# Context tokens ahead of image tokens at the start of latent layer 0, and pooled projections moved into the linear attention of latent layer 1

## The chip, the core and the metric

The kernel runs on one core of one Trainium2 chip. The metric is the device time of one execution in microseconds (us). Below, PE is TensorE, DVE is VectorE, ACT is ScalarE, POOL is GpSimd and SP is SyncE, as in the profile.

## The reference

The program is two transformer blocks in a row, in float32, on 512 image tokens and 256 context tokens of width 1024. The first block ends in a layer of 16 experts and a norm. The second block has two layers, called the latent layers 0 and 1 in the kernel; each has three branches (latent attention, a multi-scale pooling over the tokens, a gated linear attention) that a gated merge adds up. Cut to what the change touches:

```python
def second_block(x, c, ctx, c_ctx, mod_w, mod_b, pre_norm, ...):
    xc = ctx                                   # raw context tokens, not an output of the first block
    for l in range(DEPTH_2):                   # two latent layers
        ...
        x, xc = trunk_layer(x, xc, mod, mod_c, ...)
    return x

def pool_branch(zz, pool_w, pool_scale):
    pooled = multiscale_pool(zz['pool_x']).reshape(B, L, len(POOL_WINDOWS), POOL_GROUP)   # 4 groups of 128
    mixed = jnp.einsum('blgi,gio->blgo', pooled, pool_w).reshape(B, L, POOL_WIDTH)
    return mixed * pool_scale * jax.nn.silu(zz['pool_gate'])
```

Every layer starts with an rms norm and a modulation (a gain and a shift, others for context than for image) and then projects all tokens: `gla_q`, `gla_k`, `gla_v`, the small decay and key columns, and later the rest, `pool_x` among them. In layer 1 only the image tokens go on to an output, but the context still gives keys, values and states.

## The kernel before, in words

**One hand-written order per engine.** There is no scheduler. Each engine has a function that issues its instructions in a fixed order, and semaphores tie the engines together. What stands behind a waiting instruction on the same engine waits too, its DMA issues included.

**Weights.** `stream_plan` lists all weight tiles (1024 x 128, 0.5 MB) in the order of use. SP loads them into a ring of four slots of 1 MB, two tiles each. A float32 product is made of three passes with a high and a low part: ACT copies a tile's high part (`high()`), POOL subtracts it for the low part (`low()`), both into `weight_parts`, which holds two tiles. So the split of tile n+2 can't start before PE is done with tile n. `evac(..., ahead=True)` first issues that next `high()` and then copies the tile's result from PSUM.

**Tokens.** The normed tokens are in `hidden` as 8 blocks of 128 features by 768 tokens (256 context, then 512 image). DVE scales a block, ACT adds the shift and copies its high part (`hidden_high`), DVE subtracts for `hidden_low`. `project_tile` makes 128 output columns for the tokens with 8 blocks x 3 passes; `project_fresh` does it for two tiles block by block while the blocks come in; `project_tokens` makes the four `gv` tiles with tokens as rows.

**The handover from the experts to layer 0.** The last pair of experts ends with `exp_down`: sixteen steps (e, k), k outermost, in PE's order. Then ACT writes the high part `eYhi` of the experts' output, DVE the low part `eYlo`, PE combines both into the image tokens, DVE adds them to `residual`, ACT squares them, PE sums the squares ("stat", 64 products), ACT and DVE make the inverse root, PE spreads it over the partitions, and the first tiles `gq` start. `keep_warm` products, whose results nobody reads, stand in PE's gaps. The nine tiles of layer 0 that come first are `gq` 0 and 1, `gk` 0 and 1, `gv` 0 to 3, and `small`, each for all 768 tokens.

**Layer 1.** Its linear attention works through six chunks of 128 tokens, of which four (2 to 5) have an output: PE makes A, then a filler tile, then Y, and then `keep_warm(7)`, while ACT and DVE make the operands of the next chunk. Ahead of the chunks PE transposes the keys (KT), ACT copies them out, and the state updates (U) follow. After the latent attention come the pooled projections `px` 0 to 3 (four tiles on the image tokens), the pooling itself (groups 0 and 1 on POOL, 2 and 3 on DVE), the gates of the merge and its branch products. The gates of the latent attention (`mGate`) and of the pooling (into `YP`) were spilled to DRAM earlier and are reloaded here by two DMAs of 1 MB on ACT's queue; a table of counts for the pooling is loaded on POOL's queue.

Of the kernel before, what the change touches and what calls it, by code (L numbers as in the profile page):

```python
# [19 lines left out]
P = 128  # L20
D = 1024
KT = D // P
CTX, SEQ = 256, 512
TOK = CTX + SEQ
# [12 lines left out]
IMG = ((CTX, SEQ),)  # L37
CLAMP = 1280.0
# [16 lines left out]
def stream_plan():  # L55
# [42 lines left out]
    for l in LAYERS:  # L98
# [3 lines left out]
        out += cols(w, (l,), ("gq", l), B2["gq"], 2) + cols(w, (l,), ("gk", l), B2["gk"], 2)  # L102
        out += rhs(w, (l,), ("gv", l), B2["gv"], 512)

# [4 lines left out]
        out.append((("small", l), w, (l,), None, small))  # L109
# [6 lines left out]
        out += fill[0:12] + mq + fill[12:]  # L116
# [4 lines left out]
        for g in range(4):  # L121
            out += cols(w, (l,), ("px", l, g), B2["px"] + g * P, 1)
# [119 lines left out]
FILLERS = 13  # L242
POOL_ADDS = 5
# [33 lines left out]
def program(nc, dram, scratch, out):  # L277
# [19 lines left out]
    with ExitStack() as ctx:  # L297
# [389 lines left out]
        def _(pe):  # L687
# [100 lines left out]
            def project_tokens(tiles, name):  # L788

                ps = []  # L790
                for i, tile in enumerate(tiles):
                    hi, lo = weight_parts(*tile)
                    for j in range(2):
                        k = 2 * i + j
                        for t in range(TT):
                            if k == 0 and t % 2 == 0:
                                ps.append(group(*name, t // 2))
                            for n, (w, h) in enumerate(part_products(split(hi, a=2), split(lo, a=2))):
                                ins = mm(ps[t // 2][:, (t % 2) * 512:(t % 2 + 1) * 512],
                                         h[:, k, t * P:(t + 1) * P], w[:, j, :],  # L800
                                         k == 0 and n == 0, k == KT - 1 and n == 2)
                                if j == 0 and t == 0 and n == 0:
                                    refill(ins)
# [529 lines left out]
            def pair(tag, named, j, following):  # L1333
# [38 lines left out]
                def transposed(e, k):  # L1372
                    if (e, k) == (0, 0):
                        pe.wait_ge(*E.next("hidden_first"))
                    if (e, k) == (0, 4):
                        pe.wait_ge(*E.taken(tag, "HF"))

# [44 lines left out]
            for q in range(4):  # L1422
# [6 lines left out]
                ins.then_inc(psum_full, 1)  # L1429
            ps = group("stat", ("pre", 0))  # L1430
# [3 lines left out]
            keep_warm(5)  # L1434
            pe.wait_ge(*E.next("rstd_ready"))
            spread(("pre", 0), 0, range(TT))

            for l in LAYERS:
# [14 lines left out]
                keep_warm(9)  # L1453
                project_fresh([(("gq", l), t) for t in range(2)], [("gq", l, t) for t in range(2)], own)
                for t in range(2):
                    project_tile((("gk", l), t), ("gk", l, t), ALL)
                project_tokens([(("gv", l), i) for i in range(4)], ("gv", l))
                project_tile(("small", l), ("small", l), ALL)
# [20 lines left out]

                for i in range(FILL_DECAYS[l]):  # L1480
# [3 lines left out]
                if l == 1:  # L1484
                    keep_warm(6)
# [33 lines left out]
                for c in OWN_CHUNKS[l]:  # L1519
                    QI, QS, KS, QZ = gChunk(c % 2)  # L1520
                    if l == 1 and c > 2:
                        keep_warm(7)
# [27 lines left out]
                    ins.then_inc(psum_full, 1)  # L1550
                keep_warm(8)
# [75 lines left out]
                for g in range(4):  # L1627
                    project_tile((("px", l, g), 0), ("px", l, g), own)
# [28 lines left out]
        def _(act):  # L1657
# [68 lines left out]
            def token_evac(name, dst):  # L1726
# [1511 lines left out]
```

## Time and profile before

| | |
|---|---|
| median of three runs | 2940.76 us (2940.03 to 2942.37) |
| the profiled execution | 2940.52 us |
| its span in the trace | 2938.6 us |
| PE busy in the span | 2803.2 us (95%) |
| DVE, ACT, POOL busy | 1038.2, 898.5, 614.9 us |
| chain that ended last, by engine | PE 79%, DMA 8%, DVE 6%, ACT 4% |
| granted clock of PE, mean | 0.983 |

The profiled execution lies 1.9 us above its span, which is what lies around the traced program. Busy time is summed over the whole span. The chain is followed back from the last instruction, at each step to what released it. Granted clock 1.00 is the higher of PE's two levels (2.4 GHz), 0.50 the lower (1.2 GHz); values between are stretches with both.

### The profile page before, as it was taken

The numbers are of one execution on the slowest core, as the hardware profiler recorded it, in microseconds if no ns is written. First come the engines' busy times: TensorE is split into PE (matmuls) and PEld (weight loads), VectorE is DVE, ScalarE is ACT, GpSimd is POOL, SyncE is SP. The second block draws the span as 40 slices with busy tenths as digits, with TensorE's granted clock in tenths as the row PEclk, the third lists the DMA queues.
The fourth block names the chain that finished last, engine by engine and source line by source line (L and its number), as shares of the span: only waits on it lengthen the run. The fifth ranks groups of instructions, "written<-read, shape, count | busy, mean of one in ns | idle before, by whom it ended". The sixth has DMA issues, their size and how long they took to land.

```text
span 2938.6 us, 37519 instructions
## 1 busy us (share of the span) xinstructions
PE 2803.2 (95%) x15438; PEld 2097.7 (71%) x15438; DVE 1038.2 (35%) x1481; ACT 898.5 (31%) x1365; POOL 614.9 (21%) x295
## 2 busy tenths in 40 slices
PE   6999899999989999999999999999998999999998
PEld 4857777788744333338899567999997878577886
DVE  3436503411341111113375543411135076645114
ACT  5222533422331111104333244211134333344223
POOL 1302031144310000002221002322222241005443
PEclk9999999999999999999999999999998999999999
DMA  6243031122389999992122002111132231003222
GB/s 257 72 197 155 1 137 80 44 100 98 131 333 422 422 422 422 422 421 108 74 76 94 20 1 94 65 65 58 58 115 115 72 109 67 29 4 133 97 90 101
DMA packets 65217, 424.72 MB, mean 145 GB/s; under 512 B 6897, under 2 KB 6897, under 8 KB 18737
## 3 DMA queue, kind: packets, MB, share of 16 engines
q1 hardware_dynamic: 52992, 378.56, 32.8%
q0 software_dynamic: 3664, 24.67, 2.2%
q10 hardware_dynamic: 8416, 19.40, 1.8%
q8 instruction: 111, 1.82, 0.3%
q14 instruction: 34, 0.27, 0.0%
HBM read 405.56 MB, written 17.04 MB: 144 GB/s over the span
## 4 chain that ended last, share of the span: by engine, by line
PE 79%; DMA 8%; DVE 6%; ACT 4%; issue 2%; POOL 1%; SPq 0%; ACTq 0%; DVEq 0%; POOLq 0%
PE psum L700 76%; DMA ring<-in_weights 5%; PE psum L703 3%; DMA late_slots<-in_weights 2%; DVE small L2291 1%; ACT arena L1778 1%; ACT arena L1756 1%; ACT hidden_high L1747 0%; DVE arena L2749 0%; POOL weight_parts L3000 0%; DVE merged_low L2354 0%; ACT hidden L1741 0%; DMA arena<-in_t_count 0%; DVE hidden L2247 0%; ACT weight_parts L1702 0%
## 5 line engine op out<-in xcount | busy, mean ns | idle before, releaser
L700 PE MATMUL psum<-hidden_high,weight_parts 128*128 128x384 f32 (+2 forms) x3296 | 863.7, 362 | 23.1 <-DVE hidden_low L2243 8.3
L3000 POOL TENSOR_TENSOR weight_parts<-ring,weight_parts 128x1024 fp32r<-128x1024 f32 x218 | 546.1, 2507 | 1226.8 <-ACT weight_parts L1702 1226.7
L700 PEld LDWEIGHTS psum<-hidden_high,weight_parts 128*128 128x128 f32 x3296 | 601.5, 189 | 96.9 <-issue 14.6
L700 PE MATMUL psum<-hidden_low,weight_parts 128*128 128x384 f32 (+2 forms) x2160 | 650.3, 361 | 1.2 <-DVE merged_low L2354 0.7
L1702 ACT ACTIVATE weight_parts<-ring 128x1024 fp32r<-128x1024 f32 x218 | 230.5, 1059 | 1016.9 <-PE psum L700 984.9
L700 PE MATMUL psum<-arena 128*64 128x128 f32 (+8 forms) x2992 | 448.1, 358 | 10.1 <-DMA arena<-in_weights 6.5
L700 PEld LDWEIGHTS psum<-hidden_low,weight_parts 128*128 128x128 f32 x2160 | 399.4, 189 | 42.9 <-issue 2.5
L700 PEld LDWEIGHTS psum<-arena 128*64 128x64 f32 (+3 forms) x2992 | 253.7, 155 | 165.1 <-issue 130.2
L1756 ACT ACTIVATE arena<-psum 128x512 f32<-128x512 f32 (+4 forms) x224 | 159.7, 720 | 391.5 <-PE psum L700 374.9
L2372 DVE TENSOR_TENSOR arena<-arena,psum 128x512 f32<-128x512 f32 (+1 forms) x72 | 55.9, 777 | 493.1 <-PE psum L700 492.3
L700 PE MATMUL psum<-ring,arena 128*64 128x512 f32 (+1 forms) x792 | 193.4, 600 | 14.8 <-DMA ring<-in_weights 13.1
L700 PE MATMUL psum<-arena_parts,weight_parts 128*128 128x512 f32 (+1 forms) x960 | 206.1, 372 | 0.0
L700 PEld LDWEIGHTS psum<-arena_parts,weight_parts 128*128 128x128 f32 x960 | 175.0, 188 | 25.9
L703 PE MATMUL psum<-consts_sb,arena 128*128 128x128 f32 (+2 forms) x964 | 133.9, 270 | 28.1 <-ACT arena L1778 18.1
L1778 ACT ACTIVATE arena<-psum,small 128x768 f32<-128x768 f32 (+3 forms) x144 | 110.2, 766 | 148.9 <-DVE small L2291 148.6
L2291 DVE TENSOR_REDUCE small<-psum 128x1 f32<-128x768 f32 (+3 forms) x144 | 114.3, 794 | 115.7 <-PE psum L700 113.9
L703 PEld LDWEIGHTS psum<-consts_sb,arena 128*128 128x128 f32 (+2 forms) x964 | 107.8, 143 | 61.9 <-ACT arena L1778 35.0
L700 PEld LDWEIGHTS psum<-ring,arena 128*64 128x64 f32 (+1 forms) x792 | 61.2, 138 | 125.9 <-issue 77.6
L700 PE MATMUL psum<-weight_parts,hidden_high 128*128 128x512 f32 (+1 forms) x480 | 136.8, 369 | 1.0 <-DVE arena L2262 1.0
L700 PE MATMUL psum<-arena,ring 128*128 128x384 f32 (+4 forms) x344 | 123.8, 514 | 0.7 <-ACT arena L1756 0.6
L700 PEld LDWEIGHTS psum<-arena_parts 128*128 128x128 f32 x416 | 66.4, 190 | 63.5 <-issue 56.5
L700 PE MATMUL psum<-arena_parts 128*128 128x512 f32 (+3 forms) x416 | 106.9, 383 | 1.3 <-ACT arena L1906 1.0
(297 smaller groups left out, 2433.3 us busy)
## 6 DMA issues: line engine op xcount, KB each, us to landing
ring<-in_weights SPq DMA_DIRECT2D x260, 1024.0 KB, 6.9
late_slots<-in_weights SPq DMA_DIRECT2D x48, 1024.0 KB, 15.6
arena<-in_weights SPq DMA_DIRECT2D x48, 1024.0 KB, 17.4
spilled_projections<-arena ACTq DMA_DIRECT2D x14, 384.0 KB, 2.3
arena<-spilled_projections ACTq DMA_DIRECT2D x3, 1536.0 KB, 13.7
residual<-in_acts SPq DMA_DIRECT2D x4, 768.0 KB, 8.3
arena<-in_bias POOLq DMA_DIRECT2D x1, 3072.0 KB, 11.6
arena<-in_t_count POOLq DMA_DIRECT2D x2, 1536.0 KB, 10.4
```

Of the source, the lines that this page charges most:

```text
L700: return nc.tensor.matmul(o, lhsT, rhs, start=start, stop=stop)
L703: return nc.tensor.transpose(o, a, C("ident")[0:a.shape[0], 0:a.shape[0]])
L1702: act_(parts[:, i % 2, 0, :], tile_at(n), ACT.Copy).then_inc(*E.sig("high_written"))
L1756: act_(dst, src, func, **kw).then_inc(*E.read(*name))
L1778: act_(pP[:, i % 2, 0:L + CTX], ps[:, 512 - L:768], ACT.Exp, bias=negmax[:, col:col + 1], accum_out=sums[:, col:col + 1]).then_inc(*E.read ...
L2291: ins = V.reduce_max(nm, ps[:, 512 - L:768], AXX, negate=True)
L2372: tt_(to, tok_view(mSG[:, gate_slot(f, b, g), :], chunks), bank_view(ps, chunks), ALU.mult).then_inc(*E.read("branch", key, b, g))
L3000: G_.tensor_tensor(parts[:, i % 2, 1, :], tile_at(t), parts[:, i % 2, 0, :], ALU.subtract).then_inc(*E.sig("tile_split"))
```

## The change

**Layer 0.** Its nine first tiles are loaded, split and multiplied twice: first for the context tokens alone (tags with "c", 256 columns, `gv` for tokens 0 and 1), then for the image tokens. The context's norm and shift are moved into the last pair of experts: two spreads stand in PE's order at step (0, 6) of `exp_down`; eight scales, eight shifts with their high copies, and eight low subtractions stand on DVE and ACT ahead of `eYlo` and `eYhi`. The context `gq` stands ahead of "stat", the context `gk` behind it in place of a `keep_warm(5)`, and the context `gv` and `small` behind the spread of the image, in place of a `keep_warm(9)`.

**Layer 1.** The four pooled projections move out of the stretch after the latent attention: `px` 0 replaces the `keep_warm(6)` ahead of KT, and `px` 1 to 3 follow Y of chunks 2, 3 and 4 and replace `keep_warm(7)`. Their results are spilled to DRAM on ACT's queue and reloaded, 0.25 MB each, behind the two reloads of 1 MB; those of groups 2 and 3 are issued after POOL has pooled group 0 and group 1.

```diff
@@ stream_plan @@
+        for tag in (("c",), ()) if l == 0 else ((),):
+            out += cols(w, (l,), ("gq", l, *tag), B2["gq"], 2) + cols(w, (l,), ("gk", l, *tag), B2["gk"], 2)
+            out += rhs(w, (l,), ("gv", l, *tag), B2["gv"], 512)
+            out.append((("small", l, *tag), w, (l,), None, small))
...
+            out += fill[0:8] + px[0:1] + fill[8:11] + px[1:2] + fill[11:12] + px[2:3] + mq[0:1] + px[3:4] + mq[1:2]
...
+EARLY_POOLED = {2: 1, 3: 2, 4: 3}
@@ PE @@
+                    if following is None and (e, k) == (0, 6):
...
+                        pe.wait_ge(*E.next("rstd_ready"))
+                        for t in range(2):
+                            ins = mm(psum[:, 7 * 512 + t * P:7 * 512 + (t + 1) * P],
+                                     rstd[:, t:t + 1].to_broadcast([P, P]), C("ident"), True, True)
...
+            for t in range(2):
+                project_tile((("gq", 0, "c"), t), ("gqc", 0, t), CTX_ONLY)
             ps = group("stat", ("pre", 0))
...
-            keep_warm(5)
+            for t in range(2):
+                project_tile((("gk", 0, "c"), t), ("gkc", 0, t), CTX_ONLY)
             pe.wait_ge(*E.next("rstd_ready"))
-            spread(("pre", 0), 0, range(TT))
+            spread(("pre", 0), 0, range(2, TT))
+            project_tokens([(("gv", 0, "c"), i) for i in range(4)], ("gv", 0), range(2))
+            project_tile(("small", 0, "c"), ("smallc", 0), CTX_ONLY)
...
-                keep_warm(9)
-                project_fresh([(("gq", l), t) for t in range(2)], [("gq", l, t) for t in range(2)], own)
+                if l == 1:
+                    keep_warm(9)
+                project_fresh([(("gq", l), t) for t in range(2)], [("gq", l, t) for t in range(2)], IMG)
...
                 if l == 1:
-                    keep_warm(6)
+                    pooled_projection(0)
...
-                    if l == 1 and c > 2:
-                        keep_warm(7)
...
+                    if l == 1 and c in EARLY_POOLED:
+                        pooled_projection(EARLY_POOLED[c])
@@ ACT @@
+                    shift_in(modB[0], 0, CTX_ONLY)
                 act.wait_ge(*E.next("gate_set"))
                 act.wait_ge(*E.written(tag, "exp_down"))
                 act_(eYhi, cols(tag, "exp_down"), ACT.Copy, scale=eGate).then_inc(*E.sig("expert_high"))
...
+                    shift_in(modB[l], 0, IMG, then=lambda k: high() if k in (1, 3, 5) else None)
+                    evac(("gv", 0, 0), gV[:, 0:2, :].rearrange("p a n -> p (a n)"), n=1024, ahead=True)
+                    evac(("smallc", 0), gSM[:, 0:CTX], n=CTX, ahead=True)
...
+                def pooled_projection(g, s):
+                    act.wait_ge(*staged(s))
+                    evac(("px", l, g), mRaw[:, s, CTX:TOK], n=SEQ, ahead=True)
+                    act.wait_ge(*E.own())
+                    act.dma_start(dram["spill"][FILLERS + g, :, CTX:TOK], mRaw[:, s, CTX:TOK])\
+                        .then_inc(sem(f"spilled{s}"), 16)
...
+                        act.dma_start(pX[:, x0 + 280:x0 + 792], dram["spill"][FILLERS + g, :, CTX:TOK])\
+                            .then_inc(sem(f"pooled_reloaded{g}"), 16)
@@ DVE @@
+                    dve.wait_ge(*E.next("context_spread"))
+                    for k in range(KT):
+                        stt(H3[:, k, 0:CTX], R3[:, k, 0:CTX], gmB[:, k, 1:2], psum[:, 7 * 512:7 * 512 + CTX],
+                            ALU.mult, ALU.mult).then_inc(*E.sig("scaled_ready"))
+                    for k in range(KT):
+                        dve.wait_ge(*E.next("hidden_high"))
+                        tt_(Hlo[:, k, 0:CTX], H3[:, k, 0:CTX], Hhi[:, k, 0:CTX], ALU.subtract)\
+                            .then_inc(*E.sig("hidden_ready"))
                 dve.wait_ge(*E.next("expert_high"))
...
@@ POOL @@
-                    low(1)
-                    pool.wait_ge(*E.taken("px", l, g))
+                    if l == 0:
+                        low(1)
+                    pool.wait_ge(*(E.next(f"pooled_reloaded{g}", 16) if l else E.taken("px", l, g)))
```

The order of the instructions shows what stands ahead of what. First ACT at the end of the experts, before the change: `arena_parts<-psum,arena` is `eYhi`, `arena<-residual` are the squares, and the table load with its small operations is the root.

```order
L1756 ACTIVATE arena<-psum 128x1024 [waits psum_full]
L2007 ACTIVATE arena_parts<-psum,arena 128x1024 [waits psum_full,gate_set]
L2019 ACTIVATE arena<-residual 128x512 [waits residual_ready] x8
L1680 ACT_TABLE_LOAD
L1680 ACTIVATE small<-consts_sb 128x1 [waits norm_squares]
L1682 ACTIVATE small<-small 128x6 [waits psum_free0]
```

The same place of ACT in the changed kernel; the two rows on `hidden` stand eight times in a row, of which the first and the last are shown.

```order
L1790 ACTIVATE arena<-psum 128x1024 [waits psum_full]
L2040 ACT_TABLE_LOAD
L2040 ACTIVATE small<-consts_sb 128x1
L2042 ACTIVATE small<-small 128x2 [waits psum_free2]
L1766 ACTIVATE hidden<-hidden,params_sb 128x256 [waits scaled_ready]
L1769 ACTIVATE hidden_high<-hidden 128x256 [waits act_step]
...
L2046 ACTIVATE arena_parts<-psum,arena 128x1024 [waits psum_full,gate_set]
L1728 ACTIVATE weight_parts<-ring 128x1024 [waits psum_full,weights_loaded3] x2
L2061 ACTIVATE arena<-residual 128x512 [waits residual_ready] x8
L1728 ACTIVATE weight_parts<-ring 128x1024 [waits psum_full,weights_loaded0]
```

Eight pairs of shift and high copy, each waiting for a scaled block of DVE, now stand ahead of `eYhi`, and weight splits ahead of the squares.

Next, ACT after the latent attention of layer 1, before the change, from its third pooled projection on: `weight_parts<-ring` is the split of a tile, `arena<-psum` the copy of a pooled projection, and `arena_parts<-arena` the high part of the merge's first branch.

```order
L1702 ACTIVATE weight_parts<-ring 128x1024 [waits psum_full,weights_loaded1,pooled]
L2179 ACTIVATE arena<-psum 128x512 [waits psum_full]
L2184 ACTIVATE arena<-arena 128x512 [waits pool_gates_reloaded]
L2184 ACTIVATE arena<-arena 128x512 x3
L1702 ACTIVATE weight_parts<-ring 128x1024 [waits psum_full,weights_loaded2,pooled]
L2179 ACTIVATE arena<-psum 128x512 [waits psum_full]
L1812 ACTIVATE arena_parts<-arena 128x512 [waits latent_gated]
```

The same stretch of ACT in the changed kernel, from the two reloads on.

```order
L2229 DMA arena<-spilled_projections 128x4x512 [waits pool_stage_done,dve_stage_done]
L2230 DMA arena<-spilled_projections 128x4x512
L2244 DMA arena<-spilled_projections 128x512 [waits pads_zero]
L2244 DMA arena<-spilled_projections 128x512
L2250 ACT_TABLE_LOAD
L2250 ACTIVATE arena<-arena 128x512 [waits gates_reloaded]
L2250 ACTIVATE arena<-arena 128x512 x3
L2244 DMA arena<-spilled_projections 128x512 [waits pooled]
L2250 ACTIVATE arena<-arena 128x512 [waits pool_gates_reloaded]
L2250 ACTIVATE arena<-arena 128x512 x3
L2244 DMA arena<-spilled_projections 128x512 [waits pooled]
L1846 ACTIVATE arena_parts<-arena 128x512 [waits latent_gated]
```

The copies of the projections from PSUM are gone, four reloads of 128x512 stand in their place, and the two waits for `pooled` stay ahead of the first branch's high part.

## Rows read from the trace of the kernel before

**Rows 1.** The page: the chain that ended last, by engine.

```profile
PE 79%; DMA 8%; DVE 6%; ACT 4%; issue 2%; POOL 1%; SPq 0%; ACTq 0%; DVEq 0%; POOLq 0%
```

**Rows 2.** Timeline of PE, experts to layer 0: start, duration, line, operation, [idle before].

```profile
1320.29 3.65 PE L700 MATMUL psum<-arena 128*64 128x512 f32 x16
...
1328.25 3.95 PE L700 MATMUL psum<-arena_parts 128*128 128x512 f32 x16 [0.23 <-DVE arena_parts L2654]
1332.52 3.62 PE L700 MATMUL psum<-small,arena 128*128 128x2 f32 x31 [0.32 <-DVE residual L2672]
...
1342.19 4.61 PE L700 MATMUL psum<-consts_sb 128*128 128x256 f32 x10
...
1352.89 0.59 PE L700 MATMUL psum<-hidden_high,weight_parts 128*128 128x384 f32 x2 [0.62 <-DVE hidden_low L2243]
...
1429.85 1.89 PE L700 MATMUL psum<-consts_sb 128*128 128x256 f32 x8
```

**Rows 3.** Windows: length, busy of PE, PEld, DVE, ACT, POOL, then clock, DMA.

```profile
1338.00:1340.00 2.00, 2.00 (x11) 2.00 (x11) 0.00 (x0) 0.00 (x0) 0.00 (x0) 0.50 1.02 381
...
2662.00:2664.00 2.00, 2.00 (x6) 1.56 (x5) 2.00 (x2) 0.00 (x0) 1.92 (x2) 0.50 0.65 254
```

**Rows 4.** Timelines of ACT and DVE in the handover.

```profile
1325.76 1.11 ACT L2007 ACTIVATE arena_parts<-psum,arena 128x1024 fp32r<-128x1024 f32 x1 [39.03 <-PE psum L700]
...
1349.76 0.51 ACT L1740 ACTIVATE hidden<-hidden,params_sb 128x256 f32<-128x256 f32 x1 [3.82 <-DVE hidden L2247]
1350.17 0.71 ACT L1741 ACTIVATE hidden<-hidden,params_sb 128x512 f32<-128x512 f32 x1
1350.91 0.84 ACT L1747 ACTIVATE hidden_high<-hidden 128x768 fp32r<-128x768 f32 x1
...
1326.91 1.28 DVE L2654 SCALAR_TENSOR_TENSOR arena_parts<-psum,arena,arena_parts 128x1024 fp32r<-128x1024 f32 x1 [16.11 <-ACT arena_parts L2007]
```

**Rows 5.** The page's groups: POOL's low parts of the weights.

```profile
L3000 POOL TENSOR_TENSOR weight_parts<-ring,weight_parts 128x1024 fp32r<-128x1024 f32 x218 | 546.1, 2507 | 1226.8 <-ACT weight_parts L1702 1226.7
```

**Rows 6.** Timeline of PE elsewhere: split products of 256 columns.

```profile
300.10 1.43 PE L700 MATMUL psum<-arena_parts 128*128 128x256 f32 x10 [0.99 <-ACT arena L1906]
```

**Rows 7.** Timeline of PE in the linear attention of layer 1.

```profile
2393.31 2.75 PE L700 MATMUL psum<-consts_sb 128*128 128x256 f32 x12
2396.39 2.98 PE L703 MATMUL psum<-consts_sb,arena 128*128 128x128 f32 x24 [0.32 <-DVE arena L2769]
2400.38 1.53 PE L700 MATMUL psum<-arena 128*64 128x128 f32 x24 [1.01 <-ACT arena L1756]
...
2436.06 3.79 PE L700 MATMUL psum<-arena 128*128 128x64 f32 x32 [0.62 <-DVE arena L2803]
...
2450.57 3.79 PE L700 MATMUL psum<-arena 128*128 128x64 f32 x32
```

**Rows 8.** Timeline of PE after the latent attention of layer 1.

```profile
2641.33 0.50 PE L700 MATMUL psum<-hidden_high,weight_parts 128*128 128x512 f32 x1
...
2683.41 5.76 PE L700 MATMUL psum<-arena_parts,weight_parts 128*128 128x512 f32 x24
...
2699.92 3.90 PE L700 MATMUL psum<-arena,ring 128*128 128x512 f32 x8
```

**Rows 9.** The reloads after the attention: their second issue, and the landing of both.

```profile
2642.68 0.53 ACTq L2164 DMA_DIRECT2D arena<-spilled_projections  x1
...
DMA to landing us min/median/max: 5.3/9.5/13.7
```

**Rows 10.** Timelines of POOL and ACT in the same stretch: pooling, split, branch parts.

```profile
2653.13 1.52 POOL L648 TENSOR_TENSOR arena<-arena 128x798 f32<-128x798 f32 x1 [2.34 <-DMA arena<-in_t_count]
...
2660.12 3.88 POOL L648 TENSOR_TENSOR arena<-arena 128x798 f32<-128x798 f32 x2
...
2667.73 1.06 ACT L1702 ACTIVATE weight_parts<-ring 128x1024 fp32r<-128x1024 f32 x1 [6.04 <-POOL arena L656]
...
2669.17 2.18 ACT L1812 ACTIVATE arena_parts<-arena 128x512 fp32r<-128x512 f32 x4
```

More of the change, by code:

```diff
@@ L115, in stream_plan @@
         mq = cols(w, (l,), ("mq", l), B2["q"], 2)
-        out += fill[0:12] + mq + fill[12:]
+        px = [tile for g in range(4) for tile in cols(w, (l,), ("px", l, g), B2["px"] + g * P, 1)]
+        if l == 0:
+            out += fill[0:12] + mq + fill[12:]
+        else:
+            out += fill[0:8] + px[0:1] + fill[8:11] + px[1:2] + fill[11:12] + px[2:3] + mq[0:1] + px[3:4] + mq[1:2]
+            out += fill[12:]
         for h in (0, 4):
@@ L120, in stream_plan @@
         out.append((("ukv", l), "mla_w_ukv_2", (l,), None, np.r_[ukv.ravel(), ukv.ravel() + 64]))
-        for g in range(4):
-            out += cols(w, (l,), ("px", l, g), B2["px"] + g * P, 1)
+        if l == 0:
+            out += px
         for f in range(0, KT, 2):
@@ L786, in project_fresh, with project_tokens @@
                 done()
-            def project_tokens(tiles, name):
+            def project_tokens(tiles, name, tokens=range(TT)):
                 ps = []
@@ L794, in project_tokens @@
                         k = 2 * i + j
-                        for t in range(TT):
+                        for t in tokens:
                             if k == 0 and t % 2 == 0:
@@ L1626, in _ @@
                     attention(("mlac", 0), mla_score(0, False), mla_value, attn_area(MW))
-                for g in range(4):
-                    project_tile((("px", l, g), 0), ("px", l, g), own)
+                if l == 0:
+                    for g in range(4):
+                        pooled_projection(g)
                 def mixing():
@@ L1724, in modulation_rows, with token_evac @@
                 ins.then_inc(*E.read(name, "row", b))
-            def token_evac(name, dst):
+            def token_evac(name, dst, first=0):
                 for i in range(3):
                     high()
-                for p in range(TT // 2):
+                for p in range(first, TT // 2):
                     if p == TT // 2 - 1:
@@ L1746, in shift_in @@
                     act.wait_ge(*E.own())
-                    act_(Hhi[:, k, :], H3[:, k, :], ACT.Copy).then_inc(*E.sig("hidden_high"))
+                    v = slice(0, TOK) if chunks is ALL else slice(CTX, TOK)
+                    act_(Hhi[:, k, v], H3[:, k, v], ACT.Copy).then_inc(*E.sig("hidden_high"))
+                    then(k)
             def evac(name, dst, chunks=None, n=None, func=ACT.Copy, rows=(0, P), ahead=False, **kw):
@@ L2016, in _ @@
             pair("last", None)
+            high_again()
+            high()
+            high()
             for k in range(KT):
@@ L2028, in _ @@
                         act_(rSqs[:, k, :], R3[:, k, :], ACT.Square).then_inc(*E.sig("norm_squares"))
-                root(("pre", l), pick_tokens(0, TT))
+                if l == 0:
+                    for t in range(2):
+                        evac(("gqc", 0, t), gQ[:, t, 0:CTX], n=CTX, scale=0.125, ahead=True)
+                root(("pre", l), pick_tokens(*((0, TT) if l else (2, 4))))
                 if l == 0:
@@ L2664, in _ @@
                 E.end(PAIRS - 1)
+            gained(gmB, modB[0], "pre0")
+            dve.wait_ge(*E.next("ctx2_loaded", 16))
             pair("last", False)
@@ L3052, in _ @@
                 if l == 0:
+                    low(2)
                     pool.wait_ge(*E.next("ctx2_loaded", 16))
```

91 lines of the change are left out of this document (58 added, 33 removed).

## The prediction

> **What bounds the kernel now.** I read the chain first: 79% of what ended last is PE, 8% DMA and 6% DVE [rows 1]. PE stands in it nearly all the time, so work that only moves along PE gains nothing; the change can gain in the places where PE does filler, runs at its lower clock or waits, and it can lose where a moved step stands ahead of something that PE waits for. So I read those places one by one: PE's timeline from the experts' end to the first tiles of layer 0 [rows 2], the granted clock there [rows 3], ACT and DVE beside it [rows 4], then the linear attention [rows 7] and the stretch after the latent attention of layer 1 [rows 8 to 10]. In rows 2 the reader sees that from the combination (1328.25) to the first tile (1352.89) PE is formally busy, but with sums of two columns and filler; rows 3 show the clock at 0.50 in the middle of it. This is the gap that the change wants to fill with context work.
>
> **Layer 0, step by step.** The two spreads stand at the last but one step of `exp_down`, the middle of the 3.65 us row that starts at 1320.29: about 1322.0 [rows 2]. They and DVE's first scale, together 1.2 (estimate), let ACT start at 1323.2. ACT then does eight times a shift and a high copy of 128x256. The shift takes 0.41 from start to start (1349.76 to 1350.17) [rows 4]. No row has the copy: by its share of the 0.84 copy of 768 columns it is 0.28, and no more than the 0.51 that a whole operation of 256 takes; I take 0.41, between them. So 8 x 0.82 = 6.6, to 1329.8 (1328.7 to 1330.6 by the ends). Behind it in ACT's order stands `eYhi`, which started at 1325.76 and is followed by DVE's `eYlo` (1.28) and PE's combination [rows 2, 4]. So the combination moves from 1328.25 to 1332.3, **+4.1**, and PE has nothing but the ten filler products there. After so long a wait the clock falls: in the window 2662 to 2664, behind such a wait, it is 0.50 [rows 3]. I add 1.5 for that: the combination ends at 1337.8.
>
> The context `gq` is 48 products of 256 columns: 0.143 each in the row of ten with its drain [rows 6], and at least half of 5.76/24 = 0.24 for 512 columns [rows 8], which is 0.12; I take 0.13, 6.2 in all, to 1344.0. The sums took 9.7 (1332.52 to 1342.19), but their first 31 only 3.62 before the clock fell [rows 2]; I take 8, to 1352 (7.3 by the fast pitch, 9.7 as before). They bring the clock down again, so the context `gk` needs 8.5, between 6.2 and the 12.4 of the lower clock: to 1360.5. The spread ends at about 1361.6.
>
> From here the splits set the pace. Nine more tiles need nine more highs of 1.06 on ACT [rows 10] and nine lows of 2.5 on POOL [rows 5]. ACT has the image's eight blocks between them, 0.74 for the shift (1350.17 to 1350.91) and 0.56 for the high copy, two thirds of 0.84 [rows 4]: 8 x 1.3 + 3 x 1.06 = 13.6, to 1376. The context `small` waits for the third of these highs (1373.3) and its low: it runs 1375.8 to 1379. Only then is a place in `weight_parts` free for the second `gq` tile of the image: high and low, 3.6, and the image's first tile starts at S = 1382.7. A product of 512 columns takes 0.50 alone and 5.76 for 24, so one follows the other after (5.76 - 0.50)/23 = 0.229 [rows 8]. From S to the end of `small` the nine image tiles need 9 x 24 x 0.229 = 49.4 and one stall of 1 for a split, 50.4 in all. Before, that end was at 1429.85 [rows 2], so the change breaks even at S = 1379.4. My S gives **+3.3**. Where PE waits no more for splits, S could be 1368 (first rival); with the upper ends of all terms it is 1387, +8.
>
> **Layer 1, up to the attention.** `px` 0 takes 5.5 where the filler took 2.75 and a wait of 0.32 followed [rows 7]: KT +2.4. U had waited 1.01 for ACT's copies of KT [rows 7]; the high part of the next tile (1.06) and the copy of `px` 0 (0.7, as ACT's 128x512 in [rows 4]) now stand ahead of these, of which some 0.5 lies under the first transposes; that adds 1.3: U +3.7. A chunk takes 14.51 (2436.06 to 2450.57), of which its filler of 14 products is 3.2 (12 in 2.75); with `px` it takes 16.8, +2.2 [rows 7]. Three chunks change, and the one that ended in a wait of 0.62 gains that back: 3 x 2.2 - 0.6 = 6. Together **+9.7**. DVE has the time: its operands are ready within the old 14.51.
>
> **Layer 1, after the attention.** Call 2641.33 T0; the mixing of the pooled groups starts at 2699.92, T0 + 58.6 [rows 8]. The four `px` are gone from PE there. But the pooling waits now for reloads. The second 1 MB reload was issued at 2642.68 and landed 13.7 later, at T0 + 15.1 [rows 9]; that of `px` 0 stands behind it on the same queue: T0 + 15.7. The Trainium skill (DMA: Bandwidth & Descriptors, section "Queues, rings and completion order") says that each DMA engine takes the descriptors of one such queue in the order of the ring. By that `px` 0 can't land ahead of both, the term above; if it did, the counts would set POOL's start and the sum would be 4 lower, the second rival.
>
> POOL's second group took from 2660.12 to 2667.73, 7.6, with DVE at work beside it; its adds took 1.94 each against 1.52 in the first group [rows 10]. Without that it is 7.6 x 1.52/1.94 = 5.9, and the first group, one add less, 4.3. So group 0 ends at T0 + 20, and group 1, half disturbed by DVE's group 2 (6.8), at T0 + 26.8. ACT waits for it to issue the last reload (0.53), and only behind that stand the branch's high parts (2.18) and the high of its tile (1.06) [rows 9, 10]; with POOL's low of 2.5 to 3.1 the branch product starts at x = T0 + 33.5. PE has only two gate tiles until then (48 x 0.229 = 11), and waits 22.5. Then come the product 5.76, two gate tiles 11 and about 2 for the lower clock: mixing at T0 + 52.3, that is **-6.3**. Generally this part gives x - 40, and the layer x - 30: it breaks even at x = T0 + 30.
>
> **The sum.** 3.3 + 9.7 - 6.3 = 6.7 on the profiled execution's 2940.52, which lies 0.2 below the median of 2940.76 and 1.9 above its span of 2938.6. That is 2947.2, and I forecast **2947**. What this kernel's runs can tell from no change is about 0.2%, 5.9 us.
>
> **Rivals.** First, *faster*: the context work fills PE's gap without a wait. It needs ACT's eight blocks to be through before `exp_down` ends, and splits that keep up with a tile each 2.7. Then the handover is PE's own sum from 1328.25: 4 + 6.2 + 7.3 + 6.2 + 1 + 11 + 3.1, S = 1367, -12.4 in layer 0; with layer 1 as above 2931.5. It decides from S = 1370 down. For it speaks that ACT had been idle 39.03 ahead of `eYhi` [rows 4], against it that the spread comes only at 1322.0 and that two split tiles in `weight_parts` can't bridge ACT's 13.6.
>
> Second, *no change*: the small reloads land as early as the counts did, for which POOL had waited at 2653.13 [rows 10]. Then group 0 starts at T0 + 12, x is about T0 + 29.7, layer 1 gives nothing, and layer 0's +3.3 stays: 2943.5. Against it stands the one queue, for it that the first reload landed 5.3 after its issue [rows 9].
>
> Third, *slower than forecast*: POOL's three further lows in the chunks stretch DVE's operands until DVE and no longer PE sets a chunk's length, and the clock falls in each of the three new waits of PE. With 1.5 more for each chunk and 4 more for the handover: 2955.
>
> **How the numbers follow.** Chances: forecast 0.45, first rival 0.15, second 0.28, third 0.12. The forecast's own spread reaches from 2941 to 2953: S from 1379 to 1387, x by 2 either way; a fifth of it lies within 0.2%. So faster 0.16, same 0.36, slower 0.48. The range of 2933 to 2957 takes in the second and third and leaves out most of the first.
>
> **What would show it.** Right: in the changed trace `eYhi` starts near 1330 and the combination near 1332 with PE idle ahead of it; the first image tile near 1383; chunks 16.8 apart; PE idle for some 20 in one piece ahead of the first branch product, released by POOL or the parts on ACT. Wrong: if `eYhi` still starts at 1326, if no context tile waits for POOL, if the chunks keep 14.5, or if the first branch product starts before T0 + 30.

## The result, and the profile after

The changed kernel takes 2953.27 us (median of six runs, 2949.12 to 2957.52). The kernel before, run beside it, takes 2942.11 (median of six, 2940.03 to 2948.17). The ratio is 1.003 [1.002, 1.004]: **8.8 us slower**, with an interval of 5.9 to 11.8; the two medians lie 11.2 apart, near its upper end. The forecast was 2947, +6.7, in a range of 2933 to 2957.

The profiled execution took 2952.64, with a span of 2950.7, which is 12.1 longer than the span before. Of the page, busy time by engine, and below it the chain that ended last:

```profile
PE 2790.3 (95%) x15358; PEld 2082.1 (71%) x15358; DVE 1040.0 (35%) x1490; ACT 910.3 (31%) x1389; POOL 636.2 (22%) x304
...
PE 81%; DMA 8%; DVE 4%; ACT 4%; issue 2%; POOL 1%; SPq 0%; ACTq 0%; DVEq 0%; POOLq 0%
```

PE's share of the chain rose from 79% [rows 1] to 81%, and DVE's fell from 6% to 4%. These shares don't tell where the time went; the stretches do.

**The handover to layer 0.** PE's timeline, as in [rows 2]: start, duration, line, operation, [idle before <- what ended it].

```profile
1323.64 0.71 PE L707 MATMUL psum<-consts_sb,small 128*128 128x128 f32 x4
...
1327.92 2.43 PE L707 MATMUL psum<-consts_sb 128*128 128x256 f32 x10
1334.17 5.53 PE L707 MATMUL psum<-arena_parts 128*128 128x512 f32 x16 [3.82 <-DVE arena_parts L2732]
...
1345.28 10.46 PE L707 MATMUL psum<-small,arena 128*128 128x2 f32 x64
...
1362.94 1.05 PE L707 MATMUL psum<-consts_sb,small 128*128 128x128 f32 x8
...
1385.20 0.47 PE L707 MATMUL psum<-hidden_high,weight_parts 128*128 128x512 f32 x1 [3.93 <-POOL weight_parts L3078]
...
1437.10 1.89 PE L707 MATMUL psum<-consts_sb 128*128 128x256 f32 x8
```

The first row is the two spreads, the third the combination, the fourth the sums, the fifth the spread for the image, the sixth the image's first tile, the last the filler behind `small`. PE waits twice, 3.82 for the lower half of the experts' output and 3.93 for a split tile. ACT shows why the first wait is there; its timeline, first and last of the eight context blocks, then `eYhi` [rows 4]:

```profile
1324.91 0.51 ACT L1766 ACTIVATE hidden<-hidden,params_sb 128x256 f32<-128x256 f32 x1 [14.12 <-DVE hidden L2725]
...
1331.38 0.42 ACT L1769 ACTIVATE hidden_high<-hidden 128x256 fp32r<-128x256 f32 x1
1331.70 1.10 ACT L2046 ACTIVATE arena_parts<-psum,arena 128x1024 fp32r<-128x1024 f32 x1
```

The windows of the places behind the waits, as in [rows 3] (the granted clock is the third figure from the right):

```profile
1332.00:1334.00 2.00, 0.00 (x0) 0.00 (x0) 1.42 (x2) 2.00 (x3) 0.18 (x1) 1.00 0.00 0
1334.00:1336.00 2.00, 1.83 (x6) 1.51 (x7) 0.56 (x2) 0.69 (x1) 2.00 (x1) 0.78 0.00 0
1336.00:1338.00 2.00, 2.00 (x6) 1.52 (x6) 1.92 (x5) 1.28 (x3) 2.00 (x2) 0.50 0.00 0
...
1386.00:1388.00 2.00, 2.00 (x7) 1.58 (x6) 0.00 (x0) 0.00 (x0) 0.00 (x0) 0.58 0.00 0
1388.00:1390.00 2.00, 2.00 (x6) 1.59 (x6) 0.00 (x0) 0.00 (x0) 0.00 (x0) 0.56 0.00 0
```

The combination, 3.95 before [rows 2], takes 5.53 at this clock, and the image's first products run at 0.58 and 0.56 behind the second wait.

I call **handover** the time from the start of the last expert's down projection to the end of the image's `small`. It went from 119.50 (1310.35 to 1429.85) to 125.38 (1311.72 to 1437.10): **+5.9**.

**Layer 1.** PE in the linear attention, as in [rows 7]: U, then the start of the first chunk.

```profile
2412.75 1.53 PE L707 MATMUL psum<-arena 128*64 128x128 f32 x24 [1.01 <-ACT arena L1790]
...
2433.37 3.68 PE L707 MATMUL psum<-arena 128*128 128x64 f32 x32
```

The next two chunks start at 2450.09 and 2466.81, so a chunk takes 16.72 where it took 14.51. PE after the attention, as in [rows 8]: the start T0, the first branch product, the mixing.

```profile
2659.64 0.50 PE L707 MATMUL psum<-hidden_high,weight_parts 128*128 128x512 f32 x1
...
2693.64 7.39 PE L707 MATMUL psum<-arena_parts,weight_parts 128*128 128x512 f32 x24 [22.83 <-DVE arena_parts L2411]
...
2711.75 3.90 PE L707 MATMUL psum<-arena,ring 128*128 128x512 f32 x8
```

The product starts at T0 + 34.0 behind a wait of 22.83, the mixing at T0 + 52.1; before it was T0 + 58.6. POOL and DVE in this stretch, as in [rows 10]:

```profile
2675.35 1.51 POOL L655 TENSOR_TENSOR arena<-arena 128x798 f32<-128x798 f32 x1 [12.84 <-DMA arena<-spilled_projections]
...
2684.64 1.88 POOL L663 TENSOR_TENSOR arena<-arena 128x512 f32<-128x512 f32 x1
2690.15 2.68 POOL L3078 TENSOR_TENSOR weight_parts<-ring,weight_parts 128x1024 fp32r<-128x1024 f32 x1 [3.62 <-ACT weight_parts L1728]
...
2672.61 2.50 DVE L3011 TENSOR_TENSOR arena<-arena 128x512 f32<-128x512 f32 x4 [12.05 <-ACT arena L2250]
...
2688.74 4.64 DVE L2411 TENSOR_TENSOR arena_parts<-arena,arena_parts 128x512 fp32r<-128x512 f32 x4
```

POOL starts the pooling when the reload of `px` 0 lands, at T0 + 15.7, and ends its two groups at 2686.52; then ACT's high parts and DVE's low parts follow, and only the last low part (2693.38) lets PE go, 0.55 behind the end of POOL's split (2692.83).

The span's 12.1 thus divides into 5.9 for the handover, 3.6 between it and KT (2.4 of it `px` 0 in place of filler, the rest in unchanged code), 1.0 from KT to the mixing (the losses in the chunks, nearly given back behind the attention), 1.4 ahead of the handover, where the code is the same, and 0.3 behind the mixing. The 1.4 and the rest of the 3.6 are no part of the change.

### The profile page after: what moved, and what is told of

Its sections match the earlier page's. It is cut to its first block, busy times and chain, and to the rows that moved or that the text cites. A ratio compares the mean times of both kernels' runs of the same rounds, so it can differ in the third digit from the quotient of the medians.

```text
span 2950.7 us, 37443 instructions
## 1 busy us (share of the span) xinstructions
PE 2790.3 (95%) x15358; PEld 2082.1 (71%) x15358; DVE 1040.0 (35%) x1490; ACT 910.3 (31%) x1389; POOL 636.2 (22%) x304
## 4 chain that ended last, share of the span: by engine, by line
PE 81%; DMA 8%; DVE 4%; ACT 4%; issue 2%; POOL 1%; SPq 0%; ACTq 0%; DVEq 0%; POOLq 0%
PE psum L707 77%; DMA ring<-in_weights 5%; PE psum L710 3%; DMA late_slots<-in_weights 2%; DVE small L2359 1%; ACT arena L1812 1%; POOL weight_parts L3078 1%; DMA arena<-spilled_projections 1%; ACT arena L1790 1%; ACT hidden_high L1780 1%; ACT hidden L1773 0%; ACT weight_parts L1728 0%; DVE merged_low L2422 0%; DVE hidden L2315 0%; ACT hidden L1772 0%
## 5 line engine op out<-in xcount | busy, mean ns | idle before, releaser
L3078 POOL TENSOR_TENSOR weight_parts<-ring,weight_parts 128x1024 fp32r<-128x1024 f32 x227 | 567.8, 2503 | 1712.5 <-ACT weight_parts L1728 1712.4
L707 PE MATMUL psum<-hidden_low,weight_parts 128*128 128x384 f32 (+2 forms) x2160 | 657.5, 361 | 1.1 <-DVE merged_low L2422 0.6
L1728 ACT ACTIVATE weight_parts<-ring 128x1024 fp32r<-128x1024 f32 x227 | 240.0, 1059 | 1008.5 <-PE psum L707 982.7
L1790 ACT ACTIVATE arena<-psum 128x512 f32<-128x512 f32 (+5 forms) x233 | 163.0, 706 | 388.1 <-PE psum L707 373.0
L707 PE MATMUL psum<-arena_parts,weight_parts 128*128 128x512 f32 (+1 forms) x960 | 207.7, 374 | 22.8 <-DVE arena_parts L2411 22.8
L710 PEld LDWEIGHTS psum<-consts_sb,arena 128*128 128x128 f32 (+2 forms) x964 | 107.8, 142 | 62.9 <-ACT arena L1812 35.1
```

Source lines behind the costliest of these rows:

```text
L707: return nc.tensor.matmul(o, lhsT, rhs, start=start, stop=stop)
L710: return nc.tensor.transpose(o, a, C("ident")[0:a.shape[0], 0:a.shape[0]])
L1728: act_(parts[:, i % 2, 0, :], tile_at(n), ACT.Copy).then_inc(*E.sig("high_written"))
L1790: act_(dst, src, func, **kw).then_inc(*E.read(*name))
L3078: G_.tensor_tensor(parts[:, i % 2, 1, :], tile_at(t), parts[:, i % 2, 0, :], ALU.subtract).then_inc(*E.sig("tile_split"))
```

## The experiments

Each kernel is the changed one with the edit shown or named. Unchanged parts differ from one profile to the next: the code ahead of the handover is the same in all, yet the handover starts between 1308.77 (e3) and 1318.96 (e11); between the end of the handover and KT the old code differs by some 3 us (before, e1, e10). So each verdict goes by its own stretch and by the ratio to the kernel before. The stretches, each from the profile of its run:

| run | ratio | handover | T0 to product | T0 to mixing |
|---|---|---|---|---|
| before | | 119.5 | 42.1 | 58.6 |
| after | 1.003 [1.002, 1.004] | 125.4 | 34.0 | 52.1 |
| e1 layer 0 only | 1.0018 [1.001, 1.0027] | 126.6 | 41.9 | 58.4 |
| e2 layer 1 only | 1.0014 [1.0006, 1.0023] | 121.8 | 35.1 | 54.0 |
| e3 early spread | 1.0015 [1.0004, 1.0026] | 122.0 | 33.8 | 51.9 |
| e4 tile by tile | 1.0002 [0.9993, 1.0011] | 119.9 | 33.8 | 51.8 |
| e5 kept warm | 1.004 [1.0028, 1.0053] | 123.4 | 35.1 | 53.9 |
| e6 reload first | 1.0032 [1.0012, 1.0052] | 126.6 | 34.0 | 53.4 |
| e7 branch first | 1.0012 [1.0002, 1.0021] | 126.3 | 25.1 | 45.4 |
| e8 `px` 0 in updates | 1.0044 [1.003, 1.0059] | 125.7 | 33.8 | 52.0 |
| e9 both mended | 0.9964 [0.9952, 0.9976] | 113.9 | 25.1 | 45.3 |
| e10 layer 0 mended | 0.9977 [0.9967, 0.9988] | 114.9 | 41.9 | 58.4 |
| e11 old reload order | 0.9991 [0.9982, 1.0] | 113.9 | 23.1 | 51.0 |
| e12 layer 1 mended | 0.9996 [0.9987, 1.0005] | 119.7 | 25.0 | 45.5 |

**e1 and e2: one layer's part each.** e1 takes back everything in layer 1 (`px` behind the attention again, filler among the chunks), e2 everything in layer 0.

> The context pass of layer 0 alone; layer 1 is as before. My theory: ACT's eight context blocks hold up the experts' high part (combination about 4.5 us later, with PE idle ahead of it), the clock falls, and the splits of the nine extra tiles hold up the image's first tile: from the first step of the last exp_down to the end of the image's small tile some 6 us more than before, so about +6 us in all. The rival, that layer 0 is neutral and the loss is all in layer 1, expects 0 here.

> The pooled projections of layer 1 alone; layer 0 is as before. My theory: +3.7 us at the state updates, +2.2 for each of three chunks less 0.6 (together about +9.7), and about -6.3 after the attention, because PE waits some 22 us for the first branch's parts: +3 us in all. The rival, that the projections hide in the chunks and only the reload costs, expects the chunks at 14.5 us as before and a loss after the attention.

+0.18% (5.3 us) and +0.14% (4.1 us) add up to the +0.3% of the whole, so both parts lose, and both rivals fall: e1's handover is 7.1 longer than before, and e2's chunks are 16.72 apart. The old code of the handover takes 119.5, 121.8 and 119.7 (before, e2, e12), the changed code 125.4, 126.6, 126.6, 126.3 and 125.7 (after, e1, e6, e7, e8): means of 120.3 and 126.1, so the +5.9 of the one pair is no accident of its two profiles.

**e3: the two spreads earlier.** They moved from the last but one step of the down projection to its third.

```
-  if following is None and (e, k) == (0, 6):
+  if following is None and (e, k) == (0, 2):
```

> The changed kernel with the spread of the context's root four steps earlier in the last exp_down, step (0, 2) in place of (0, 6), so that DVE and ACT have about 7 us more. My theory: ACT is through with the eight context blocks before exp_down ends, PE's wait of 3.8 us ahead of the combination goes, the combination takes 4 and not 5.5 us, and everything behind it up to the image's first tile is 5 to 6 us earlier: -5.5 us against the changed kernel. The rival, that the splits of the extra tiles set the time whatever ACT does before, expects less than -2 us at the image's first tile.

PE's timeline: the two spreads, and the combination.

```profile
1313.89 0.71 PE L707 MATMUL psum<-consts_sb,small 128*128 128x128 f32 x4
...
1327.69 3.96 PE L707 MATMUL psum<-arena_parts 128*128 128x512 f32 x16 [0.23 <-DVE arena_parts L2732]
```

The 3.82 wait became 0.23, and the combination took 3.96 again. The image's first tile stood 4.5 earlier, but the handover gained only 3.4: from that tile to the end of `small` it took 53.1 and not 51.9, behind a wait of 3.93 that stayed and a granted clock of 0.50 to 0.52 for the first 6 us. The gain is less than the 5.5 expected, but PE's first wait and the clock's fall behind it are gone. So it was the place of the spread, by way of ACT's eight blocks, that delayed the combination.

**e4: the image's two `gq` tiles one after the other** and not interleaved, so that the first needs only its own split.

```
-  project_fresh([(("gq", l), t) for t in range(2)], [("gq", l, t) for t in range(2)], IMG)
+  if l == 0:
+      pe.wait_ge(*E.next("hidden_ready", KT))
+      for t in range(2):
+          project_tile((("gq", l), t), ("gq", l, t), IMG)
+  else:
+      project_fresh([(("gq", l), t) for t in range(2)], [("gq", l, t) for t in range(2)], IMG)
```

> The changed kernel with the image's two gq tiles of layer 0 multiplied one after the other, and not in turns block by block. My theory: the first tile needs only its own split, which is there about 3 us earlier, while the second is split beside it: the wait of 3.9 us ahead of the image's first tile becomes about 1, the later wait of 0.9 goes, and the clock falls less: -4 to -5 us against the changed kernel. The rival, that the image's blocks are what PE waits for, expects no change.

PE's timeline, the image's first tile:

```profile
1384.23 0.47 PE L707 MATMUL psum<-hidden_high,weight_parts 128*128 128x512 f32 x1 [1.02 <-issue]
```

The wait of 3.93 for the second split became 1.02, and the handover fell by 5.5: 2.7 by the earlier start, 2.8 because the tiles then took 49.1 and not 51.9. This one edit brings the whole kernel back to 1.0002, which can't be told from no change.

**e5: filler in place of the first wait.**

```
-            keep_warm(5)
+            keep_warm(12)
```

> The changed kernel with twelve filler products (0.49 us each) in place of five ahead of the combination in layer 0's handover, so that PE's wait of 3.8 us there is filled and nothing else moves. My theory that the combination takes 5.5 and not 4 us because the clock falls behind that wait: 4.0 again, and the context gq starts 1.5 us earlier; the image's first tile then moves by at most the same 1.5. The rival, that the combination is stretched by what it waits for (the high and low parts arrive in pieces), expects 5.5 as before.

The 24 products, the combination, and the window in which the changed kernel had 0.50:

```profile
1328.80 5.45 PE L707 MATMUL psum<-consts_sb 128*128 128x256 f32 x24
1335.04 3.96 PE L707 MATMUL psum<-arena_parts 128*128 128x512 f32 x16 [0.80 <-DVE arena_parts L2732]
```

```profile
1336.00:1338.00 2.00, 2.00 (x11) 1.54 (x10) 1.62 (x4) 0.66 (x2) 2.00 (x2) 1.00 0.00 0
```

The clock stays at 1.00 (2.4 GHz) and the combination takes 3.96 and not 5.53. The handover fell by 2.0, but the ratio's interval overlaps that of the changed kernel: in the time this gain was not seen. The fall of the clock behind a wait is shown, and its worth here is 1.6, about my term of 1.5.

**e6: the small reloads ahead of the two large ones** on ACT's queue, for groups 0 and 1 (`reload_pooled` issues one of them).

```
...
+                if l == 1:
+                    reload_pooled(0)
+                    reload_pooled(1)
...
-                act.wait_ge(*E.next("pads_zero"))
+                if l == 0:
+                    act.wait_ge(*E.next("pads_zero"))
```

> The changed kernel with the reloads of pooled projections 0 and 1 of layer 1 issued ahead of the two reloads of 1 MB on ACT's queue. My theory: POOL's first group had started 15.7 us after the attention because its reload stood behind the two; now the table of counts comes last, about 12 after the attention, and the first branch product starts 3 to 4 us earlier (30 in place of 34 after the attention): -3.5 us. The rival, that all transfers share the 16 DMA engines and the order of issue on one queue doesn't matter, expects the reload to land at 15 again and no change.

POOL's first operation of the pooling, and DVE's gating and low parts:

```profile
2670.96 1.51 POOL L655 TENSOR_TENSOR arena<-arena 128x798 f32<-128x798 f32 x1 [8.80 <-DMA arena<-in_t_count]
```

```profile
2673.60 6.28 DVE L3020 TENSOR_TENSOR arena<-arena 128x512 f32<-128x512 f32 x4 [13.39 <-ACT arena L2259]
...
2686.19 6.79 DVE L2420 TENSOR_TENSOR arena_parts<-arena,arena_parts 128x512 fp32r<-128x512 f32 x4
```

POOL started 4.0 earlier, released by the counts (T0 + 11.7, with T0 at 2659.28): `px` 0 is no longer what POOL waits for. This edit also takes away ACT's wait for `pads_zero` ahead of the small reloads, but between e9 and e11 below, which both lack it and differ only in the order on the queue, POOL's start moves from T0 + 11.3 to T0 + 15.5. So it was the place on the queue that delayed `px` 0. But the product stayed at T0 + 34.0, and the mixing came at T0 + 53.4. DVE's four gatings now ran beside POOL and took 6.28 and not 2.50, its low parts 6.79 and not 4.64, and what POOL won DVE lost. So the second rival's sum (x = T0 + 29.7) was wrong even where its condition holds.

**e7: the first branch ahead of the pooling groups.** With e6's reloads, ACT does the branch tile's split and the branch's high parts right behind the gating and waits for the pooling only then; DVE takes the low parts ahead of its group 2, POOL the tile's low ahead of its groups.

```
+                    high()
...
+                        if b == 0:
+                            act.wait_ge(*E.next("latent_gated"))
+                            branch_highs_of(("l", l), 0)
+                            next_reload(2)
...
-                pooled(2)
-                merge(("l", l), own, mixing, late=lambda: pooled(3))
+                if l == 0:
+                    pooled(2)
+                merge(("l", l), own, mixing, late=lambda: pooled(3), early=(lambda: pooled(2)) if l else None)
```

> As the run with the reloads first, and besides the first branch's high parts and the first gates stand on ACT ahead of the waits for the pooling, its low parts on DVE ahead of group 2, and the split of its weight tile on POOL ahead of group 0. My theory that PE's 22.8 us ahead of the first branch product come from the order on ACT and DVE: the product starts 18 to 20 after the attention in place of 34. Then the second gate of the pair waits until DVE is through with group 3, about 34 to 37 after the attention, and the mixing starts at 40 to 44 in place of 52: -8 to -12 us against the changed kernel. The rival, that the chain of reload, pooling and reload sets the end in any case, expects the mixing at 48 or later.

DVE's gating and low parts, then PE's first branch product (T0 is 2655.11):

```profile
2669.35 7.08 DVE L3046 TENSOR_TENSOR arena<-arena 128x512 f32<-128x512 f32 x4 [13.32 <-ACT arena L2260]
...
2677.22 2.68 DVE L2444 TENSOR_TENSOR arena_parts<-arena,arena_parts 128x512 fp32r<-128x512 f32 x4 [0.80 <-ACT arena_parts L1842]
```

```profile
2680.16 7.94 PE L707 MATMUL psum<-arena_parts,weight_parts 128*128 128x512 f32 x24 [13.88 <-DVE arena_parts L2444]
```

The product came at T0 + 25.1 and the mixing at T0 + 45.4, 6.7 earlier than in the changed kernel, but short of the 18 to 20 and 40 to 44 that were expected. The order on ACT, DVE and POOL, which this edit changes together, held nine of PE's 22.8; 4.6 of the rest are DVE's gating, stretched from 2.50 to 7.08.

**e8: `px` 0 among the updates** in place of the filler there, so that U has ACT's copies as before; ACT's copy of `px` 0 moves along.

```
-                    pooled_projection(0)
+                    keep_warm(6)
...
-                            keep_warm(8)
+                            pooled_projection(0)
```

> The changed kernel with pooled projection 0 of layer 1 in place of the eight filler products among the state updates; the six filler products ahead of the key transposes are back. My theory: the transposes start 2.4 us earlier and their copies on ACT wait for no projection (1.5), while the projection takes 1.8 more than the filler in its new place: about -2 us from the end of the fillers to the first chunk. The rival, that the projection's 5.5 us cost the same wherever they stand, expects no change.

PE's timeline, the first product of the moved projection:

```profile
2422.49 0.77 PE L707 MATMUL psum<-hidden_high,weight_parts 128*128 128x512 f32 x1 [3.79 <-DVE arena L2898]
```

A miss. U came early again (KT to U 3.99), but U to the first chunk took 27.66 and not 20.62. The filler writes into PSUM that nothing reads; a projection needs a place of its own there, and PE waited 3.79 until DVE had read one free. In all +3.1 where -2 was expected.

**e9, e10, e11, e12: the mended versions.** e9 joins e3, e4 and e7; e10 has only layer 0's part of it (layer 1 as before), e12 only layer 1's. e11 is e9 with the small reloads behind the large ones again, and nothing else:

```
+                act.dma_start(mGate[:, :, c0:TOK], spilled(5)).then_inc(sem("gates_reloaded"), 16)
+                act.dma_start(YP[:, :, c0:TOK], spilled(9)).then_inc(sem("pool_gates_reloaded"), 16)
                 if l == 1:
                     reload_pooled(0)
                     reload_pooled(1)
-                act.dma_start(mGate[:, :, c0:TOK], spilled(5)).then_inc(sem("gates_reloaded"), 16)
-                act.dma_start(YP[:, :, c0:TOK], spilled(9)).then_inc(sem("pool_gates_reloaded"), 16)
```

> The changed kernel with both edits of layer 0 (context spread at step (0, 2), the image's gq tiles one after the other) and both of layer 1 (small reloads first, first branch's parts ahead of the waits for the pooling). My theory: the terms add up, -4.5 and -5.5 in layer 0's handover and -6.7 after the attention, so about 16 us less than the changed kernel and 7 less than the kernel before. The rival, that what is gained in the handover is given back by the same clock or the same splits, expects at most -8 against the changed kernel, level with the kernel before.

> The context pass of layer 0 alone with its two edits (spread at step (0, 2), the image's gq tiles one after the other); layer 1 is as before. My theory: from the first step of the last exp_down to the end of the image's small tile 115 to 116 us, in place of 119.5 before and 126.6 with the pass alone: -4 us against the kernel before. The rival, that the context pass can't pay because its nine extra splits always hold up the image, expects 119 or more.

> As the run with both layers mended, but with the reloads in the changed kernel's order (the two of 1 MB first). My theory that DVE's gating was stretched to 7.1 us there by POOL's pooling beside it: now POOL starts behind the gating, DVE gates in 2.5, the first branch product starts 18 to 21 after the attention in place of 25, and the mixing at 44 to 46, as DVE's group 3 still ends near 38. So the same time within 2 us. The rival, that the earlier reload is worth its 4 us, expects the mixing 3 to 4 us later.

> The pooled projections of layer 1 alone with small reloads first and the first branch's parts ahead of the waits; layer 0 is as before. My theory: +10 us up to the attention, -13 after it: -3 us against the kernel before. The rival, that the extra length of the chunks can't be won back, expects 0 or more.

e9 takes 2935.21 beside 2944.97 for the kernel before: **0.9964, 10.6 us faster**. The changed kernel had lost 8.8; 7 less than the kernel before was expected. e10 carries 6.8 of it, where 4 was expected; e12 alone (-1.2, from -3.8 to +1.5) can't be told from no change, nor from the -3 expected. By its stretches e12 loses the same 10.0 up to the attention and wins 13.1 behind it. In e9's timeline of PE the handover's two waits are down to 0.23 and 1.02 (combination, image's first tile), and the branch product comes at T0 + 25.1:

```profile
1334.65 3.96 PE L707 MATMUL psum<-arena_parts 128*128 128x512 f32 x16 [0.23 <-DVE arena_parts L2772]
...
1380.25 0.47 PE L707 MATMUL psum<-hidden_high,weight_parts 128*128 128x512 f32 x1 [1.02 <-issue]
...
2675.90 8.18 PE L707 MATMUL psum<-arena_parts,weight_parts 128*128 128x512 f32 x24 [13.97 <-DVE arena_parts L2449]
```

e11 was a miss for me. The product came two earlier than in e9, since the gating ran without POOL, but the mixing later. DVE and, below, PE (T0 is 2657.01):

```profile
2669.87 2.50 DVE L3051 TENSOR_TENSOR arena<-arena 128x512 f32<-128x512 f32 x4 [11.94 <-ACT arena L2265]
2673.16 6.71 DVE L2449 TENSOR_TENSOR arena_parts<-arena,arena_parts 128x512 fp32r<-128x512 f32 x4 [0.80 <-ACT arena_parts L1847]
```

```profile
2700.19 0.77 PE L707 MATMUL psum<-hidden_high,weight_parts 128*128 128x512 f32 x1 [6.08 <-DVE arena L2480]
```

Pooling now ran beside the low parts and DVE's own two groups; DVE reached the product's result (L2480) so late that PE waited 6.08 ahead of a gate tile, and the mixing came at T0 + 51.0. The early reload is worth 5.7 there, with the branch first; without it (e6 beside the changed kernel) nothing.

## Why the prediction was right, and the step that was mis-sized

**Layer 0: the mechanism was right, the term was too small**, +3.3 forecast, +5.9 in the profile. I take 1.4 off the times of after, by which the stretch starts later. The combination starts at 1332.8 (forecast 1332.3), ends at 1338.2 (1337.8), and the spread ends at 1362.6 (1361.6). In between, the sums took 10.3 and not 8, which the context `gk` made good in part (7.3 and not 8.5). The image's first tile starts at S = 1383.8 (1382.7), the 1.1 of the steps before it. The other 1.5 lies behind S, in "nine image tiles and one stall, 50.4": they took 51.9, since the 3.93 wait ahead of the first leaves the clock at 0.58 and 0.56 there. I had charged the lower clock behind the first wait, but not behind the second, which my own S contained: that term of the sum was put at nothing. e4 shows it: with a wait of 1.02 the same stretch takes 49.1. The other profiles of this code make the term larger: 52.7, 52.7 and 52.6 in e1, e6 and e7, behind the same wait of 3.93.

**Layer 1 up to the attention: right.** KT +2.4 as forecast; KT to U +1.5 (1.3); three chunks +6.1 (6), each 16.72 (16.8). Together +10.0 where I had +9.7. The third rival's slower DVE did not set the chunks: all three took 16.72. That these 10.0 come from the moved projections is read from the rows and from e2 and e12, which have them too; no run wins them back in their place (e8 tried and lost).

**After the attention: the times were right, the last link was another.** The second 1 MB reload landed 13.6 after its issue, and `px` 0 behind it, as I had the order. POOL starts at T0 + 15.7 (15.7), its groups end at T0 + 19.9 and 26.9 (20, 26.8), the product starts at T0 + 34.0 (33.5) behind a wait of 22.8 (22.5), the mixing at T0 + 52.1 (52.3): -6.5 where I had -6.3. But I had named POOL or ACT as what ends the wait; it was DVE's low parts, 4.64 beside POOL. POOL's low ended 0.55 earlier, so the size held by a near tie, which is luck: in e2, with the same code of layer 1, it is POOL's split that ends the wait. e6 shows that it was more than a name: with POOL 4.0 earlier nothing was won.

**The rivals.** The first (context work fills the gap) asked for ACT to be through before the down projection ends, and for splits that keep up. e3 and e4 meet these conditions, and the handover falls to 114.9 in e10, below the 119.5 of before: the rival was a true mechanism, which this placing of the steps missed. Its size was not true: 4.6 and not 12.4, as PE still waits 1.41 and 0.96 for POOL's splits in e9, and the sums take 8.9 where it had 7.3. The second fell in e6 for another reason than the one I had against it. Of the third, DVE's part did not come, but the clock behind a new wait did; it is the term that the forecast lacked.

In sum +5.9, +10.0 and -6.5 are +9.4; the measured change is 8.8 (5.9 to 11.8).

## What to carry to other kernels

Work that is put ahead of a late operation on an engine that runs in order delays that operation by whatever is not done by then (here 4.6 of 6.8); find where the input of the moved work is made, and move that first (e3). Filler that is replaced by real work may have been free of what real work needs: a place in PSUM, a split, a copy. Where two engines stretch each other's operations, a gain on one can be lost on the other, so an earlier start is only worth what the last of the chain wins by it (e6).

## What the runs showed of the hardware

DVE's operations with both inputs in SBUF stretch in these runs while POOL works, and far more than POOL's do. Four gatings of 128x512 take 2.50 with POOL idle (e11), and 6.28 (e6) and 7.08 (e7) beside its pooling; four low parts take from 2.68 (e7, POOL idle) to 6.79 (e6, beside its splits). POOL's add of 128x798 takes 1.51 alone and 3.88 for two beside DVE, 1.94 each (e6). The Trainium skill (SBUF — State Buffer, section "SBUF: two separate sides") says that a DVE instruction with two SBUF inputs and a GpSimd instruction that reads SBUF need the same pair of ports, that whichever starts first holds it for its whole length, and that the other blocks. That the two contend agrees; that DVE loses most is only in these numbers.

PE's clock fell to 0.78 and then 0.50 (1.2 GHz) once work resumed behind a wait of 3.82 and stayed at 1.00 in the same place with filler of 5.45 in the gap, which left a wait of 0.80 (e5).
